# A two-layer decoder step on one core: first chunk in halves, the grouped norm turned in three banks, router rows turned once in fp32, choices in pieces, six banks for the last rows

## The edit

The first chunk is split, rounded and left over in two halves, and TensorE's first two blocks of it wait for the left half. The grouped norm is turned in three banks with the next two blocks turned ahead of a product, the pooled rows are written by tile straight into the row buffer, and two of the chunk splits stand at other places. The rows for the experts are turned from an fp32 copy with the gain (`xg`, eight new copies on ScalarE) by one transpose a block, where two fp32r matmuls a block stood. The counts are formed by four wider matmuls. ScalarE and VectorE split expert 0's gathered rows ahead of the chunk. `choices` is cut into pieces between unrolled steps of expert 6. The last scatter uses six banks and another order, and its first part waits for the first half of `y_lo` alone. The query scores wait for one half of `qT`, and the per-round `select(0)` moves from behind the last expert into it.

```diff
-            hi_static(act, 0)
+            act.wait_ge(raw_full[0], 16)
+            nc.scalar.activation(whi[:, 0, 0:CW // 2], raw[:, 0, 0:CW // 2], ACT.Copy).then_inc(S["left_hi"], 1)
+            nc.scalar.activation(whi[:, 0, CW // 2:], raw[:, 0, CW // 2:], ACT.Copy).then_inc(hi_ready, 1)
...
-            mem_lo_of(0, (0, 1, 2, 3))
-            lo_static(dve, 0)
+            mem_lo_of(0, (0, 1))
+            dve.wait_ge(S["left_hi"], 1)
+            V.tensor_tensor(wlo[:, 0, 0:CW // 2], raw[:, 0, 0:CW // 2], whi[:, 0, 0:CW // 2].bitcast(F), ALU.subtract)\
+                .then_inc(S["left_lo"], 1)
+            mem_lo_of(0, (2, 3))
+            dve.wait_ge(hi_ready, 1)
+            V.tensor_tensor(wlo[:, 0, CW // 2:], raw[:, 0, CW // 2:], whi[:, 0, CW // 2:].bitcast(F), ALU.subtract)\
+                .then_inc(lo_ready, 1)
...
# grouped norm, ScalarE
-                hi_static(act, c0 + 10)
+                hi_static(act, c0 + 10, c0 + 11, c0 + 12)
...
-                hi_static(act, c0 + 11, c0 + 12)
...
-                hi_static(act, c0 + 13)
-                act.wait_ge(S["b_out"], l + 1)
-                sum_squares(b_rows, N_B)
+                for t in range(3):
+                    act.wait_ge(S["b_out"], 3 * l + t + 1)
+                    sum_squares(b_rows, N_B, (t,), signal=t == 2)
                 turn_hi(l, (0, 1))
...
+                hi_static(act, c0 + 13)
+                turn_hi(l, (2, 3))
                 act.wait_ge(S["os_done"], l + 1)
...
-                turn_hi(l, (2, 3, 4, 5))
+                turn_hi(l, (4, 5))
...
# grouped norm, VectorE
                 turn_lo(l, (2,))
                 lo_static(dve, c0 + 13)
+                turn_lo(l, (3,))
                 scale_rows(ob, rstd_event(l, E_O), N_O, cols=slice(DA + DB, D))
-                turn_lo(l, (3, 4, 5))
+                turn_lo(l, (4, 5, 6))
                 lo_static(dve, c0 + 14)
-                turn_lo(l, (6, 7))
+                turn_lo(l, (7,))
...
# grouped norm, TensorE
+                rows_of(0)
+                rows_of(1)
+                times_rows(0)
+                rows_of(2)
+                for k in range(1, KD - 2):
+                    rows_of(k + 2)
+                    times_rows(k)
+                times_rows(KD - 2)
+                times_rows(KD - 1)
...
# router, ScalarE (behind the four first and the four last blocks)
+                nc.scalar.activation(xg[:, k, :], xT[:, k, :], ACT.Copy, scale=gains[:, 1, G_FFN, k:k + 1])\
+                    .then_inc(S["xg_out"], 1)
...
# router, TensorE
-                        T.matmul(out, hT_hi[:, k, tok], ident_r[:, :], start=True, stop=False)
-                        last = T.matmul(out, hT_lo[:, k, tok], ident_r[:, :], start=False, stop=True)
...
+                    last = T.transpose(bank[ROW_BANKS[2 * t + n]][0:ROWS[t], (k % 4) * P:(k % 4 + 1) * P],
+                                       src[:, k, t * P:t * P + ROWS[t]], ident)
...
+            counts = bank[1][:, P_AT:P_AT + 4 * NE]
+            T.matmul(counts, before, mask[:, :, :].rearrange("p t e -> p (t e)"), start=True, stop=True)
             for t in range(3):
-                r = ROWS[t]
-                for s_ in range(t):
-                    T.matmul(bank[1][0:r, P_AT + t * NE:P_AT + (t + 1) * NE], ones[:, 0:r], mask[:, s_, :], start=s_ == 0, stop=False)
-                T.matmul(bank[1][0:r, P_AT + t * NE:P_AT + (t + 1) * NE], before[0:r, 0:r], mask[0:r, t, :], start=t == 0, stop=True)
...
+                last = T.matmul(counts[:, (t + 1) * NE:], ones, mask[:, t:t + 1, :].to_broadcast([P, 3 - t, NE]),
+                                start=False, stop=True, skip_group_check=True)
...
# start of the experts, ScalarE (VectorE likewise)
                 q, w, cb, lap, g0 = regs(0)
+                for b in range(2):
+                    gathered_hi(q, 0, b)
                 for slot in range(3):
...
-                for b in range(2):
-                    gathered_hi(q, 0, b)
...
# expert 6, VectorE
-                            choices()
-                            select(e + 1)
...
+                            pieces = [choose, lambda: choices(0), lambda: choices(1), in_table, lambda: select(e + 1)]
+                            for s in range(2, STEPS - 2):
+                                step(cb, g0, s)
+                                if s % 2 == 0:
+                                    pieces[s // 2 - 1]()
...
# the last rows: TensorE, VectorE, ScalarE
-                        pe.wait_ge(S["x_added"], r * 6 + m_ + 1)
-                        T.matmul(bank[n][0:rr, :], selT[:, t * P:t * P + rr], y_hi[:, n * 512:(n + 1) * 512],
+                        pe.wait_ge(S["y_last_out"], r * 2 + n + 1)
+                        T.matmul(bank[m_][0:rr, :], selT[:, t * P:t * P + rr], y_hi[:, n * 512:(n + 1) * 512],
                                  start=True, stop=False)
...
-                        add(e, 0, 1, 2, 3, 4, 5)
+                        add(e, *LAST_ORDER)     # 0, 2, 1, 3, 4, 5
...
-                act.wait_ge(S["x_added"], n_rounds * 6 + (2 if t == 2 else 0))
+                act.wait_ge(S["x_added"], n_rounds * 6 + (0, 1, 3)[t])
```

More of the change, by code:

```diff
@@ L65 @@
 FILL_LEFT = NE * SLOTS - FILL * (UP_CH - UP_CH % RAWS)
-SETTLES = 11
+SETTLES = 12
 NEVER = -3.0e38
@@ L288, in build @@
         MEM_BANKS = (0, 1, 4, 5)
+        TURN_BANKS = (0, 1, 6)
         ROW_BANKS = (3, 4, 5, 6, 7, 2)
         L_AT, P_AT = 32, 64
+        LAST_ORDER = (0, 2, 1, 3, 4, 5)
         flat = lambda z: z[:, :, :].rearrange("p a b -> p (a b)")
@@ L663, in _ @@
                 hi_of_x(l, G_FFN, 0, 1, 2, 3)
+                if l:
+                    act.wait_ge(stored, 16 * (MEM_STORES + LAYER_STORES * DEPTH))
+                    for k in range(4):
+                        with_gain(k)
                 hi_static(act, c_next + 1)
@@ L672, in _ @@
                 square_of_x(2 * l, 7)
+                if l:
+                    for k in range(4, KD):
+                        with_gain(k)
                 if l == 0:
@@ L858, in turn_lo @@
                     dve.wait_ge(turned_hi, KD * l + k + 1)
-                    V.scalar_tensor_tensor(out=hT_lo[:, k, :], in0=bank[k % 2][:, 0:NT],
+                    V.scalar_tensor_tensor(out=hT_lo[:, k, :], in0=bank[TURN_BANKS[k % 3]][:, 0:NT],
                                            scalar=gains[:, l, G_GROUP, k:k + 1], in1=hT_hi[:, k, :].bitcast(F),
@@ L932, in _ @@
                 for f in range(2):
-                    last = V.scalar_tensor_tensor(out=qT[:, f, :], in0=bank[4 + f][:, 0:NT], scalar=HD ** -0.5,
-                                                  in1=rB[:, :], op0=ALU.mult, op1=ALU.mult)
-                last.then_inc(S["q_out"], 1)
+                    V.scalar_tensor_tensor(out=qT[:, f, :], in0=bank[4 + f][:, 0:NT], scalar=HD ** -0.5,
+                                           in1=rB[:, :], op0=ALU.mult, op1=ALU.mult).then_inc(S["q_out"], 1)
                 def own(q_, f, p):
@@ L1011, in _ @@
                 last.then_inc(S["a_out"], 1)
-                lo_static(dve, c0 + 12)
-                dve.wait_ge(S["y_done"], 3 * l + 3)
+                dve.wait_ge(S["xn_blank"], l + 1)
                 for t in range(3):
                     r = ROWS[t]
-                    last = V.tensor_tensor(b_rows[0:r, t, :], bank[3 + t][0:r, 0:DB], s_pool[0:r, :], ALU.mult)
-                last.then_inc(S["b_out"], 1)
-                dve.wait_ge(S["xn_blank"], l + 1)
+                    dve.wait_ge(S["y_done"], 3 * l + t + 1)
+                    V.tensor_tensor(b_rows[0:r, t, :], bank[3 + t][0:r, 0:DB], s_pool[0:r, :], ALU.mult)\
+                        .then_inc(S["b_out"], 1)
                 scale_rows(ug, rstd_event(l, E_A), N_A, cols=slice(0, DA))
                 turn_lo(l, (0, 1))
+                dve.wait_ge(S["b_out"], 3 * l + 3)
                 scale_rows(b_rows, rstd_event(l, E_B), N_B, cols=slice(DA, DA + DB))
@@ L1116, in _ @@
             link(last)
-            for t in range(3):
-                r = ROWS[t]
-                last = V.tensor_scalar(mask[0:r, t, :], left[0:r, t, :], 0.5 * NEVER, None, ALU.is_le)
+            for t0, t1, r in ((0, 2, P), (2, 3, NS)):
+                last = V.tensor_scalar(mask[0:r, t0:t1, :], left[0:r, t0:t1, :], 0.5 * NEVER, None, ALU.is_le)
             last.then_inc(S["pos_in"], 1)
@@ L1122, in _ @@
             dve.wait_ge(S["pos_in"], 1)
-            for t in range(3):
-                r = ROWS[t]
-                last = V.tensor_scalar(posm[0:r, t, :], mask[0:r, t, :], FAR, -FAR, ALU.mult, ALU.add)
+            for t0, t1, r in ((0, 2, P), (2, 3, NS)):
+                last = V.tensor_scalar(posm[0:r, t0:t1, :], mask[0:r, t0:t1, :], FAR, -FAR, ALU.mult, ALU.add)
             link(last)
             dve.wait_ge(S["pos_done"], 1)
-            for t in range(3):
-                r = ROWS[t]
-                last = V.tensor_tensor(posm[0:r, t, :], posm[0:r, t, :], bank[1][0:r, P_AT + t * NE:P_AT + (t + 1) * NE], ALU.add)
```

(104 more changed lines are left out.)

32 lines of the change are left out of this document (14 added, 18 removed).

## The computation

```python
def mixing_sublayer(x, pool_prefix, pos0, chunk_len, mk, mv, g_norm, w_in, g_v, w_s, b_s,
                    w_pool, s_pool, g_group, w_out):
    h = rmsnorm(x, g_norm)
    p = h @ w_in                      # u, v, xb, q
    ...
    a_out, v_rows = mixer_a(u, v, g_v, w_s, b_s, chunk_len)
    b_out = mixer_b(ext, n_prefix, pos0, w_pool, s_pool)
    x_out = mixer_x(q, mk, mv)
    merged = jnp.concatenate([rmsnorm(a_out, g_group[:D_A]),
                              rmsnorm(b_out, g_group[D_A:D_A + D_B]),
                              rmsnorm(x_out, g_group[D_A + D_B:])], axis=-1)
    return x + merged @ w_out, v_rows, ext[:, -POOL_BUF:]

def moe_swiglu(x, w_router, wg, wu, wd):
    logits = xf.astype(jnp.float32) @ w_router.astype(jnp.float32)
    vals, idx = lax.top_k(logits, TOP_K)
    wts = jax.nn.softmax(vals, axis=-1)
    gates = jnp.sum(jax.nn.one_hot(idx, N_EXPERTS, dtype=jnp.float32) * wts[..., None], axis=1)
    for e in range(N_EXPERTS):
        out = out + gates[:, e:e + 1] * swiglu(xf, wg[e], wu[e], wd[e]).astype(jnp.float32)
    ...
```

## Baseline

| | |
|---|---|
| time, median of 3 runs | 1500.94 us (1499.5 to 1501.42) |
| the profiled execution, own time | 1504.31 us |
| its span in the trace | 1502.6 us |
| busy: PE, VectorE, ScalarE, GpSimd | 97%, 78%, 63%, 7% of the span |
| shares of the chain that ended last | PE 89%, ScalarE 3%, VectorE 3%, issue 2% |
| 1000 to 1460 us | PE 456.94 of 460 us busy, VectorE 409.78, DMA share 0.96, 372 GB/s |
| 1480 us to the end | PE 9.44 of 23 us busy, VectorE 11.07 |

### One profiled run, no edit

One profiled execution on the slowest core, in us unless ns is written; L12 is line 12 of the kernel. 1 busy time (PEld: TensorE's weight loads), 2 busy tenths in 40 slices (PEclk: granted clock), 3 DMA queues, 4 the chain that ended last, 5 costly groups with the idle time before them and its releaser, 6 DMA issues.

```text
span 1502.6 us, 21721 instructions
## 1 busy us (share of the span) xinstructions
PE 1455.8 (97%) x7712; PEld 1239.2 (82%) x7712; DVE 1175.2 (78%) x1113; ACT 952.2 (63%) x914; POOL 112.2 (7%) x132
## 2 busy tenths in 40 slices
PE   7998999999999999999999999999999999999996
PEld 5888999999888778888888888888888887888774
DVE  6546776645546588888888888888888888889996
ACT  7535433344444667777777777777777776777773
POOL 1211311002122200000000000000000000001021
PEclk9999999999999899999999999999999999999998
DMA  9524687655422699999999999999999999999991
GB/s 376 224 91 150 228 273 273 238 180 185 174 86 85 245 367 362 360 395 363 357 390 365 364 383 378 369 367 384 369 353 395 370 360 356 362 371 362 390 384 64
DMA packets 67282, 456.32 MB, mean 304 GB/s; under 512 B 7636, under 2 KB 7930, under 8 KB 15639
## 3 DMA queue, kind: packets, MB, share of 16 engines
q1 hardware_dynamic: 59543, 427.91, 75.1%
q0 software_dynamic: 5680, 20.49, 3.5%
q10 hardware_dynamic: 2016, 7.34, 1.2%
HBM read 434.10 MB, written 21.88 MB: 303 GB/s over the span
## 4 chain that ended last, share of the span: by engine, by line
PE 89%; ACT 3%; DVE 3%; issue 2%; ACTq 0%; POOL 0%; DMA 0%; DVEq 0%; POOLq 0%; SPq 0%
PE bank L321 28%; PE bank L323 28%; PE bank L322 28%; ACT whi L305 2%; PE bank L1800 2%; DVE wlo L309 1%; ACT junk L537 1%; DVE x L1220 1%; PE bank L1553 0%; PE bank L1778 0%; DVE stage L1008 0%; PE bank L1755 0%; ACTq L776 0%; DMA stage<-in_mem 0%; DVE hT_lo L859 0%
## 5 line engine op out<-in xcount | busy, mean ns | idle before, releaser
L309 DVE TENSOR_TENSOR wlo<-raw,whi 128x2048 fp32r<-128x2048 f32 x401 | 918.6, 2291 | 187.8 <-ACT whi L305 186.6
L305 ACT ACTIVATE whi<-raw 128x2048 fp32r<-128x2048 f32 x401 | 767.1, 1914 | 155.4 <-PE bank L323 154.5
L321 PE MATMUL bank<-whi,gT_hi 128*128 128x512 f32 x896 | 364.8, 407 | 3.3 <-DVE gT_lo L1225 3.3
L323 PE MATMUL bank<-whi,gT_lo 128*128 128x512 f32 x896 | 355.5, 397 | 0.0
L322 PE MATMUL bank<-wlo,gT_hi 128*128 128x512 f32 x896 | 354.3, 395 | 0.0
L323 PEld LDWEIGHTS bank<-whi,gT_lo 128*128 128x128 f32 x896 | 169.3, 189 | 39.6
L321 PEld LDWEIGHTS bank<-whi,gT_hi 128*128 128x128 f32 x896 | 169.9, 190 | 37.6 <-issue 3.5
L322 PEld LDWEIGHTS bank<-wlo,gT_hi 128*128 128x128 f32 x896 | 170.1, 190 | 34.7
L321 PE MATMUL bank<-whi,eT_hi 128*128 128x512 f32 x448 | 177.4, 396 | 1.9 <-DVE eT_lo L1240 1.9
L322 PE MATMUL bank<-wlo,eT_hi 128*128 128x512 f32 x448 | 177.1, 395 | 0.0
L323 PE MATMUL bank<-whi,eT_lo 128*128 128x512 f32 x448 | 176.2, 393 | 0.0
(11 more groups left out here) (253 smaller groups left out, 1476.1 us busy)
## 6 DMA issues: line engine op xcount, KB each, us to landing
raw<-in_stream SPq DMA_DIRECT2D x402, 1024.0 KB, 5.6
x_slots<-zero POOLq DMA_DIRECT2D x18, 640.0 KB, 6.4
rows_e<-x_slots ACTq DMA_DIRECT2D x7, 512.0 KB, 7.5
y_slots<-y_rows ACTq DMA_DIRECT2D x7, 512.0 KB, 6.2
const<-in_const SPq DMA_DIRECT2D x1, 1192.0 KB, 21.7
stage<-in_mem SPq DMA_DIRECT2D x2, 512.0 KB, 4.3
xn<-in_x_prompt SPq DMA_DIRECT2D x1, 1024.0 KB, 11.0
out_y_prompt<-xm SPq DMA_DIRECT2D x2, 512.0 KB, 2.6
```

Source lines behind the costliest of these rows:

```text
L305: nc.scalar.activation(whi[:, slot % SPL, :], raw[:, slot, :], ACT.Copy).then_inc(hi_ready, 1)
L309: nc.vector.tensor_tensor(wlo[:, slot % SPL, :], raw[:, slot, :], whi[:, slot % SPL, :].bitcast(F), ALU.subtract).then_inc(lo_ready, 1)
L321: nc.tensor.matmul(out, a_hi, b_hi, start=start, stop=False, **kw)
L323: return nc.tensor.matmul(out, a_lo, b_hi, start=False, stop=stop, **kw)
```

## Expected

The prediction took TensorE to bound the kernel almost everywhere. Its terms, 1.8, 3.5, 3, 2.5 and 1.8 us, summed to 12.6, taken as 11 because some waits only move: 1490 us, range 1485 to 1496.

## Measured

The edit saved 1.4% of the run time.

The changed kernel takes 1479.47 us (median of 4, 1479.05 to 1480.59) against 1500.22 us for the kernel before (1499.38 to 1501.42): a ratio of 0.9861, interval 0.9849 to 0.9873, 20.8 us faster. The profiled execution after took 1480.59 us with a span of 1478.0 us, 24.6 us less than the span before. The profiled execution before, at 1504.31 us, was slower than every one of the four timed ones, which is why the spans differ by more than the medians.

A forecast was written before the change was run, and what follows sets the result against it.

The forecast's parts named there:

- the five places: Where TensorE idles or does removable work: start, grouped norm with query scores, router, choices and end; together 12.6 us.
- the strongest way to slower: VectorE, busy 8.95 of 10 us in the experts, falls behind with the pieces between unrolled steps; near 1505 us, slower 0.03.
- Its other half: ScalarE's new copies and reordered splits open fresh TensorE waits in the norms and router; with VectorE's lateness, near 1505 us.
- under half: Grouped norm, both layers: share of the 8.2 us of six TensorE waits for turned blocks that the change should take away.
- The 1.6 us taken off the sum: Whole kernel: some waits will only move, since another engine stands close behind, so 11 us was taken instead of 12.6.
- The grouped norm, forecast with the queries at 3.5 us: Both layers: turning two blocks ahead and moving the chunk split cut waits; with earlier query scores 3.5 us.
- The router, forecast at 3 us: Router: second matmuls go, counts shrink, gathered rows go ahead of a chunk split; less ScalarE's copies, net 3 us.
- The named saving: Router: a block's second matmul goes; with the shrunken counts, TensorE should reach the plain transposes 3 us sooner.
- What was forecast at half a microsecond: Router: the gathered rows go ahead of a chunk split, for half a microsecond more.
- The start, forecast at 1.8 us: First chunk: left half ready about 2 us sooner, second half still in time; 1.8 us of TensorE's 5.5 us wait.
- The choices, forecast at 2.5 us: Choices: 2.2 us lost to 13 matmuls in 5 us, another to slow matmuls behind; in pieces, 2.5 us come back.
- The last rows, forecast at 1.8 us: End: TensorE and VectorE take turns from first scatter to fourth add; six banks and three earlier adds give 1.8 us.

## Review

### Why the prediction was right in direction and too small by half

Forecast were 1490 us and 11 us of gain; measured were 1479.47 us and 20.8 us. The direction was right and four of the five places gave time; the strongest way to slower (VectorE late in the experts) did not come: with the choices between the steps TensorE waited 0.3 us for them instead of 2.0. Its other half, a fresh wait in the router behind ScalarE's new copies, did come, at 1.6 us. The step that failed is the size of the grouped norm: "under half" of 8.2 us of waits was taken as removable, and 8 us came back, which with the query scores is 5 to 6 us of the 9.8 us missed. The 1.6 us taken off the sum for waits that would only move were not lost either. The main cause of the measured gain is the grouped norm of the two layers: with its old order alone put back the changed kernel took 1488.28 us, 8.8 us more (8.0 us by the traces). The second is the router stretch: with all its parts put back it took 1484.03 us, 4.6 us more. By the traces, the last rows give 2.3 us, the choices 1.6 to 3.2 and the queries 0.8. The sum is 17 to 20 us of the 20.8; it mixes chips, and medians with single traces, so the rest is not assigned.

**The grouped norm, forecast with the queries at 3.5 us.** This step failed. The prediction read 8.2 us of waits of TensorE for turned blocks and took "under half" of them as removable, supposing that the rest would move to the next engine. The waits fell to 1.6 us and nothing moved: 8.8 us for the norm alone, and in the traces 4.0 us in each layer. Of these 8.0 us, 6.6 are idle time of TensorE; the other 1.4 lie in time that the profile counts as busy, and no run tells what they are. The reason is in the order on VectorE, before and then after, each with TensorE's first product of block 3 behind it (start us, us, engine, line, operation, tiles, and in brackets the idle time and what ended it):

```profile
125.52 0.52 DVE L859 SCALAR_TENSOR_TENSOR hT_lo<-bank,const,hT_hi 128x288 fp32r<-128x288 f32 x1 [2.70 <-ACT hT_hi L546]
125.96 2.28 DVE L309 TENSOR_TENSOR wlo<-raw,whi 128x2048 fp32r<-128x2048 f32 x1
128.16 0.86 DVE L852 TENSOR_SCALAR xn<-ob,rstd 128x256 f32<-128x256 f32 x3
128.94 0.93 DVE L859 SCALAR_TENSOR_TENSOR hT_lo<-bank,const,hT_hi 128x288 fp32r<-128x288 f32 x2
...
129.50 0.40 PE L321 MATMUL bank<-hT_hi,whi 128*128 128x288 f32 x1 [1.20 <-DVE hT_lo L859]
```

```profile
122.94 0.52 DVE L876 SCALAR_TENSOR_TENSOR hT_lo<-bank,const,hT_hi 128x288 fp32r<-128x288 f32 x1 [2.12 <-ACT hT_hi L548]
123.37 2.28 DVE L311 TENSOR_TENSOR wlo<-raw,whi 128x2048 fp32r<-128x2048 f32 x1
125.57 0.51 DVE L876 SCALAR_TENSOR_TENSOR hT_lo<-bank,const,hT_hi 128x288 fp32r<-128x288 f32 x1
126.68 0.87 DVE L869 TENSOR_SCALAR xn<-ob,rstd 128x256 f32<-128x256 f32 x3 [0.60 <-POOL rstd L424]
...
126.29 0.38 PE L323 MATMUL bank<-hT_hi,whi 128*128 128x288 f32 x1
```

Before, block 3 came behind a split of 2.28 us and a scaling of 0.86 us, 3.4 us behind block 2, and TensorE, one block ahead, ran dry: it waited 1.2 us for it. After, block 3 comes right behind the split, and TensorE has two more turned blocks to work on while the split runs; the scaling now waits for its own norm factor and not for the split. The same happened at block 6, 1.3 us. The third wait of each layer, for block 0, is another matter: it fell from 1.6 to 0.8 us. Before, ScalarE rounded a chunk, and only then squared the pooled rows, ahead of the turned blocks:

```profile
116.54 1.92 ACT L305 ACTIVATE whi<-raw 128x2048 fp32r<-128x2048 f32 x1 [0.17 <-ACT junk L537]
...
120.38 0.89 ACT L546 ACTIVATE hT_hi<-bank,const 128x288 fp32r<-128x288 f32 x2
```

After, that chunk comes behind them. With two banks again but the new places the kernel took 1481.95 us, 2.5 us more; with three banks and the old places 1483.85 us, 4.4 us more; with neither 8.8 us more. The kernel with the old places also released the pooled rows all at once, so the 4.4 us are those of both. They are the larger part, and each part hides some of what the other leaves.

**The router, forecast at 3 us.** Mis-sized and partly for a wrong reason. The trace of before shows 10.3 us in this stretch, but that execution was one of the dear ones: its granted clock was 0.50 from 488 to 496 us, in the middle of busy matmuls, so its counts and transposes ran at half the rate. The kernel before with only the order at expert 0 changed ran the same matmuls with the clock at 1.00 in its profiled execution of 1495.51 us, and other executions of it took up to 1501.97 us. So 2.0 us for the counts and 4.36 us for 20 transposes, which the prediction took as their prices, were half-clock prices; at full clock the old counts take 1.3 us. In that execution of 1495.51 us the router stretch took 8.1 us less than in the trace of before, of which 1.8 us is the shorter wait for the gathered rows; so an estimated 6 of the 10.3 us are slow matmuls of one execution. The named saving, a block's second matmul, is real but nets nothing: 48 matmuls with the sums and the logits took 5.5 us where the transposes with them take 3.6 us, yet the eight new copies on ScalarE, forecast at 0.5 us, make TensorE wait 1.6 us. With the pairs alone put back the kernel took 1480.04 us, 0.6 us more. What was forecast at half a microsecond, the gathered rows ahead of the chunk at expert 0, carries more: TensorE's wait there is 1.5 us instead of the 3.3 us of before,

```profile
PE bank L321 <- DVE gT_lo L1225: 3.3, 1, 3.3
```

and putting the old order back took the kernel to 1483.25 us, 3.8 us more (1481.55 us in the profiled execution, whose trace shows the longer wait and a clock that held). In the kernel before the new order alone gave 4.3 us. All parts put back together cost 4.6 us: three executions took 1483.35 to 1484.29 us and the profiled one, whose clock fell among the pairs of matmuls, 1488.91 us.

The Trainium skill, page "TensorE: Matmul & The Clock Gate", section "Part 1: The HAM clock gate (the "warmup" mystery)", says that the window by which the gate judges is free-running and is not reset when a kernel starts, so that the point of the switch to full speed varies from run to run. The executions here are in keeping with that: ten of the same kernel had mean granted clocks from 0.990 to 0.997 and times from 1495.5 to 1502.0 us. Where in each of them the clock switched is known for the profiled one alone.

**The start, forecast at 1.8 us.** This step failed too. TensorE did begin earlier, by 2.3 us, but 0.3 us is what was left, and even that is not the change's: the first load landed 0.5 us later in the trace of before, and in two traces with the old start in which it did not, VectorE had written the third chunk's rest by 24.77 and 24.84 us, against 24.90 us in the changed kernel. ScalarE before and after:

```profile
20.98 1.90 ACT L305 ACTIVATE whi<-raw 128x2048 fp32r<-128x2048 f32 x1
```

```profile
20.67 1.90 ACT L307 ACTIVATE whi<-raw 128x2048 fp32r<-128x2048 f32 x1
```

It works without a pause from 8 us on, through the copies of `mem`, the splits and the squares, and rounds the third chunk only 0.3 us sooner. TensorE was earlier for work that another engine hands out at an unchanged pace.

**The choices, forecast at 2.5 us for the stall and the slow matmuls behind it.** Right in kind; the traces say 3.2 us. Two other kernels kept the old choices: the kernel before with the experts' rows alone changed, and with the order at expert 0 alone changed. In their traces this stretch was 1.6 and 1.5 us shorter than in the trace of before, which had a fall of the clock behind the stall (granted 0.76 from 1265 to 1270 us, 1.00 in theirs). About half of the 3.2 us is the stall and half the clock.

**The last rows, forecast at 1.8 us.** Right in kind, 2.3 us. From the rounding of `y_hi` to the first squares it took 6.49 us before (1485.61 to 1492.10) and 4.30 us after (1463.39 to 1467.69). TensorE and VectorE no longer take turns, as the prediction had it. But part is again the clock: before, it was granted 0.50 from 1490 to 1492 us, and the four scatter matmuls in front of the last of these adds took 2.1 us, where four took 0.9 us after, so an estimated 1.1 us of the gain is their rate. The two other traces with the old last rows had that fall as well; the changed kernel's clock held until its matmuls were done.

What stays open: which instructions of TensorE make a fall of the clock likely was not found; kernels with the pairs of matmuls both had it and did not. Nor is it shown how much of the 20.8 us of the medians is clock. The first load of an expert's rows took 3.84 us to issue in the trace of before and 3.65 us in that of before with the order at expert 0 alone changed, and 0.4 us in the eight others, the changed kernel among them. It makes up 1.6 us of the router's 10.3 in the two traces; why it comes was not tried. The changed kernel was not timed beside the kernels that the parts were put back in, so their differences of 0.6 to 8.8 us can hold an offset of a chip; the norm's is borne out by its trace, which is 8.5 us longer.

### What to carry to other kernels

Where a bound engine waits for a short piece of another engine's work that stands behind a long one in its queue, price the whole wait as removable unless the trace shows what would hold it next, and put the long piece where the waiting engine has work in hand: here a buffer more and a better place together gave 8.8 us where either alone gave less. An earlier start was worth only what the engine that feeds the next pieces gained with it, here nothing. Before a row is taken as a price, look at the granted clock of its window and at whether the profiled execution's time is the median: here it was 3.4 us above, and the rows carried slow matmuls that other executions did not have.

### What the runs showed of the hardware

TensorE's clock fell to its lower level in the midst of unbroken matmuls, not only behind idle time: in the windows 482 to 486 and 484 to 488 us of the kernel before TensorE was busy 4.00 of 4.00 us and the granted clock went to 0.97 and 0.72, then to 0.50. The changed kernel with all the router's old parts did the same from 474 to 482 us (0.94, then 0.50, busy 4.00 of 4.00). What TensorE ran were matmuls of 128 columns with a weight load each. The same instructions kept 1.00 in the execution of 1495.51 us. That one kernel's ten executions spread over 6.5 us in 1498, and the three with the highest mean granted clock (0.997) were the fastest, the two with the lowest (0.990) the slowest.
